# Loading and splitting the first w_in unit in two parts, and a new order of the first transfers

### Which function is being tuned?

```python
def reference(x, norm_mix_g, w_in, ...):
    xn = rmsnorm(h, norm_mix_g)                    # 256 x 1024
    z = xn @ w_in                                  # 1024 x 8192, one combined projection
    c_b, c_c, c_x, q, k, v, g_conv, g_attn = jnp.split(z, splits, axis=-1)
    y_conv = (c_b * short_conv(c_c * c_x, conv_w)) @ w_conv_out
    ...                                            # rope(q), rope(k), causal attention over 16 heads
    merged = jax.nn.sigmoid(g_conv) * y_conv + jax.nn.sigmoid(g_attn) * (attn @ w_attn_out)
    h = h + merged @ w_out
    hn = rmsnorm(h, norm_ffn_g).reshape(b * s, d)
    h = h + moe(hn, router_w, router_b, ...)       # top 4 of 32 experts, 12 MB of weights each
    return rmsnorm(h, norm_final_g)
```

### Which lines change?

Unit 0 is loaded by two transfers of four chunks each, the first right behind x, the second behind the table's identity and the gains. Unit 1 comes next, then the rest of the table, then units 2 to 7; the taps, the router's weights and bias and a gain vector follow behind the eight ring loads. ScalarE rounds and scales half a unit at a time, VectorE's first half of the low part of unit 0 is made in two quarters between the chunks of `a_lo`, and TensorE starts on the first quarter. The scaling of the router's weights on VectorE moves from ahead of unit 0 to unit 8.

```diff
@@ sync
+            def load_first_unit(half):
+                rows = slice(half * KH * P, (half + 1) * KH * P)
+                c0 = MIX_UNITS[0][2]
+                sp.dma_start(ring[:, 0, half * UNIT // 2:(half + 1) * UNIT // 2].rearrange("p (k n) -> p k n", k=KH),
+                             w_in[rows, c0:c0 + COLS].rearrange("(k p) n -> p k n", p=P)).then_inc(
+                                 (first_in, slot_in[0])[half], 16)
+
             for t in range(TT):
                 sp.dma_start(h_tok[:, t, :], x[t * P:(t + 1) * P, :]).then_inc(x_in[t], 16)
+            load_first_unit(0)
             sp.dma_start(tb("ident"), table[:, 0:P]).then_inc(ident_in, 16)
             sp.dma_start(g_mix[:], norm_mix_g).then_inc(gain_in, 16)
-            load_unit(0)
+            load_first_unit(1)
+            load_unit(1)
             sp.dma_start(tab[:, P:], table[:, P:]).then_inc(table_in, 16)
-            load_unit(1)
+            for n in range(2, RING):
+                load_unit(n)
             sp.dma_start(taps[:], conv_w).then_inc(small_in, 16)
             sp.dma_start(r_w[:], router_w.rearrange("(k p) e -> p k e", p=P)).then_inc(small_in, 16)
             sp.dma_start(r_b[:], router_b.partition_broadcast(P)).then_inc(small_in, 16)
             sp.dma_start(g_col[:], norm_ffn_g.rearrange("(k p) -> p k", p=P),
                          allow_slow_non_contiguous=True).then_inc(small_in, 16)
-            for n in range(2, N_MIX):
+            for n in range(RING, N_MIX):
@@ tensor, project(n)
-                pe.wait_ge(lo_dve, n + 1)
+                pe.wait_ge(*((lo_first, 1) if n == 0 else (lo_dve, n + 1)))
...
                 for k in range(KC):
                     if n == 0:
                         pe.wait_ge(x_lo_ready, k + 1)
+                    if n == 0 and k == 2:
+                        pe.wait_ge(lo_dve, 1)
@@ scalar
-            wait_unit(act, 0)
             for half in range(2):
                 cols = slice(half * (UNIT // 2), (half + 1) * (UNIT // 2))
+                act.wait_ge((first_in, slot_in[0])[half], 16)
                 act.copy(w_hi[0][:, cols], ring[:, 0, cols]).then_inc(hi_first if half == 0 else hi_done, 1)
-            for c in range(KC):
-                act.wait_ge(x_flipped, c + 1)
-                act.activation(a_hi[:, c, :], ps[:, c, 0:SEQ], ACT.Copy,
-                               scale=g_mix[:, c:c + 1]).then_inc(a_hi_ready, 1)
+                for c in range(half * KH, (half + 1) * KH):
+                    act.wait_ge(x_flipped, c + 1)
+                    act.activation(a_hi[:, c, :], ps[:, c, 0:SEQ], ACT.Copy,
+                                   scale=g_mix[:, c:c + 1]).then_inc(a_hi_ready, 1)
@@ vector
-                dve.wait_ge(*((hi_first, 1) if n == 0 else (hi_done, n + 1)))
+                dve.wait_ge(hi_done, n + 1)
...
-            lo_half(0)
             dve.wait_ge(gain_in, 16)
+            dve.wait_ge(hi_first, 1)
             for c in range(KC):
+                if c % 2 == 0 and c < KH:
+                    cols = slice(c * COLS, (c + 2) * COLS)
+                    dve.tensor_tensor(w_lo[0][:, cols], ring[:, 0, cols], w_hi[0][:, cols].bitcast(F32),
+                                      ALU.subtract).then_inc(lo_first if c == 0 else lo_dve, 1)
                 dve.wait_ge(a_hi_ready, c + 1)
...
             dve.wait_ge(table_in, 16)
-            dve.wait_ge(small_in, 16 * 4)
-            dve.tensor_tensor(r_w[:], r_w[:], g_col[:].unsqueeze(2).to_broadcast([P, KC, EXPERTS]),
-                              ALU.mult).then_inc(router_ready, 1)
             for n in range(N_MIX):
                 name, i, _ = MIX_UNITS[n]
+                if n == ATTN_FROM - PER_GROUP:
+                    dve.wait_ge(small_in, 16 * 4)
+                    dve.tensor_tensor(r_w[:], r_w[:], g_col[:].unsqueeze(2).to_broadcast([P, KC, EXPERTS]),
+                                      ALU.mult).then_inc(router_ready, 1)
```

More of the change, by code:

```diff
@@ L292, in build @@
         slot_in = [sem(f"slot_in{i}") for i in range(RING)]
+        first_in = sem("first_in")
+        lo_first = sem("lo_first")
         unit_used = sem("unit_used")
```

### What did one profiled run look like?

The page is one execution under the profiler, slowest core; times in us unless marked ns, Lnnn a source line. Parts: engine busy times, 40 slices in busy tenths (PEclk is TensorE's granted clock), DMA queues, the critical chain, the costliest instruction groups (busy, mean ns, idle before and its releaser), DMA issues.

```text
span 1230.5 us, 14432 instructions
## 1 busy us (share of the span) xinstructions
PE 1194.2 (97%) x6200; PEld 601.8 (49%) x6200; DVE 331.8 (27%) x649; ACT 297.6 (24%) x486; POOL 155.3 (13%) x60
## 2 busy tenths in 40 slices
PE   8999999999999999999999999999999999999995
PEld 8989888787333333433333333343333333333332
DVE  4737932353111112211211111211121111111113
ACT  5856544433111111111111111111111111111112
POOL 3563366762000000000000000000000000000000
PEclk9999999999999999999999999999999999999998
DMA  9965345679899999999999999999999999999993
GB/s 275 323 183 170 111 142 200 239 266 370 353 431 426 427 429 427 428 427 427 428 426 429 427 428 427 427 427 428 428 427 429 426 428 428 428 428 426 428 428 156
DMA packets 65379, 454.10 MB, mean 369 GB/s; under 512 B 6528, under 2 KB 27136, under 8 KB 40736
## 3 DMA queue, kind: packets, MB, share of 16 engines
q1 hardware_dynamic: 65312, 453.14, 90.2%
HBM read 452.07 MB, written 1.05 MB: 368 GB/s over the span
## 4 chain that ended last, share of the span: by engine, by line
PE 73%; DMA 19%; DVE 3%; ACT 2%; SPq 1%; POOL 1%; issue 1%; DVEq 0%; ACTq 0%
PE ps L839 27%; DMA buffer<-in_w_gate_up 18%; PE ps L892 16%; PE ps L660 10%; PE ps L637 6%; PE ps L786 3%; PE ps L804 2%; PE ps L806 2%; PE ps L833 2%; PE ps L877 1%; ACT area_b L1097 1%; PE ps L798 1%; DMA ring<-in_w_in 1%; DVE w_lo L1138 1%; POOL w_lo L547 1%
## 5 line engine op out<-in xcount | busy, mean ns | idle before, releaser
L839 PE MATMUL ps<-buffer,area_b 128*64 128x512 f32 x2048 | 463.1, 598 | 14.3 <-DMA buffer<-in_w_gate_up 14.3
L839 PEld LDWEIGHTS ps<-buffer,area_b 128*64 128x64 f32 x2048 | 140.7, 137 | 304.7 <-issue 272.0
L892 PE MATMUL ps<-buffer,area_b 128*64 128x512 f32 x1024 | 228.5, 599 | 3.7
L547 POOL TENSOR_TENSOR w_lo<-ring,w_hi 128x1024 fp32r<-128x1024 f32 x44 | 140.2, 3187 | 132.8 <-ACT w_hi L946 120.1
L1375 DVE TENSOR_SCALAR area_a<-ps 128x512 f32<-128x512 f32 x32 | 22.1, 692 | 449.0 <-PE ps L839 449.0
L892 PEld LDWEIGHTS ps<-buffer,area_b 128*64 128x64 f32 x1024 | 71.0, 138 | 135.7 <-issue 126.7
L1391 DVE SCALAR_TENSOR_TENSOR y_lo<-ps,w_slot,y_hi 128x512 fp32r<-128x512 f32 x64 | 48.1, 751 | 273.8 <-ACT y_hi L1103 242.6
L946 ACT CAST w_hi<-ring 128x2048 fp32r<-128x2048 f32 x43 | 82.1, 1910 | 98.3 <-PE ps L660 61.3
L637 PE MATMUL ps<-a_hi,w_hi 128*128 128x256 f32 x320 | 92.4, 289 | 4.3 <-DVE a_lo L1251 3.6
L637 PE MATMUL ps<-a_lo,w_hi 128*128 128x256 f32 x320 | 91.3, 285 | 0.0
L637 PE MATMUL ps<-a_hi,w_lo 128*128 128x256 f32 x320 | 91.2, 285 | 0.0
(11 more groups left out here) (155 smaller groups left out, 1017.0 us busy)
## 6 DMA issues: line engine op xcount, KB each, us to landing
buffer<-in_w_gate_up SPq DMA_DIRECT2D x128, 2048.0 KB, 31.2
buffer<-in_w_down SPq DMA_DIRECT2D x64, 2048.0 KB, 32.6
ring<-in_w_in SPq DMA_DIRECT2D x32, 1024.0 KB, 6.3
ring<-in_w_conv_out SPq DMA_DIRECT2D x4, 1024.0 KB, 5.1
ring<-in_w_attn_out SPq DMA_DIRECT2D x4, 1024.0 KB, 5.0
ring<-in_w_out SPq DMA_DIRECT2D x4, 1024.0 KB, 5.0
h_tok<-in_x SPq DMA_DIRECT2D x2, 512.0 KB, 4.1
out_hidden<-area_a SPq DMA_DIRECT2D x4, 256.0 KB, 2.6
```

The lines of the kernel that those rows point to most:

```text
L547: pool.tensor_tensor(w_lo[n % AHEAD][:, UNIT // 2:], ring[:, n % RING, UNIT // 2:], w_hi[n % AHEAD][:, UNIT // 2:].bitcast(F32), ALU.subtr ...
L839: mm = pe.matmul(ps[h * SLOTS:(h + 1) * SLOTS, GATE + b, :], xg_t[:, 2 * (u % 2) + r2, (u // 2) * SLOTS:(u // 2 + 1) * SLOTS], buffer_of(i ...
L892: return pe.matmul(ps[h * SLOTS:(h + 1) * SLOTS, Y0 + n, :], act_t[:, r2, v * SLOTS:(v + 1) * SLOTS], buffer_of(it, GU_UNITS + v)[:, lo:lo ...
```

### How fast was the old version?

| | |
|---|---|
| time, median of 3 runs | 1231.6 us (1230.04 to 1234.18) |
| the profiled execution | 1232.32 us, span 1230.5 us |
| granted TensorE clock, mean | 0.994 |
| PE busy | 1194.2 us (97%) |
| DVE, ACT, POOL busy | 331.8, 297.6, 155.3 us |
| DMA | 454.10 MB, mean 369 GB/s |
| chain that ended last | PE 73%, DMA 19%, DVE 3%, ACT 2% |

### What was predicted before the run?

TensorE, almost never idle from the first projection, was taken as the bound. Open were 3.6 + 1.7 + 0.7 = 6.0 us; a 0.8 us gap and 0.2 us late start left 5.0 net: 1226.8 us, between 1223.8 and 1230.2.

### Faster or slower?

New time over old: 0.9966, so close to no change.

The kernel after takes 1227.23 us (median of 11 runs, 1226.01 to 1229.53) against 1231.6 us before (1228.88 to 1234.18, 11 runs); the ratio is 0.9966, 95% interval 0.9956 to 0.9976, so 4.2 us less (3.0 to 5.4). 4.8 us were forecast. The profiled execution took 1227.23 us with a span of 1225.5 us; PE is busy 1192.9 us (97%), DVE 330.0, ACT 297.7 and POOL 154.8 us, and the mean clock is 0.995: nothing in these sums tells of the change. It is seen in the first 35 us.

A forecast was written before the change was run, and what follows sets the result against it.

The forecast's parts named there:

- The front gap: Between flips and unit 0: TensorE idles 3.58 us; with halves, about 0.8 us plus 0.2 us of late start.
- The clock: Behind the front gap: TensorE runs 5.30 us at a mean clock of 0.68, losing 1.7 us more.
- The late load as a term of 0.7 us: Unit 2, issued at 14.09 us behind the small vectors, leads to unit 3's start at 34.38; only 0.7 us is its.
- The router scaling goes where VectorE has room: In the mixing stage, behind the front: the moved scaling finds room on VectorE; no size given.
- The experts just start earlier: Expert stage: weights at 428 GB/s, TensorE busy 784 of 800 us; the stage only starts earlier.
- The end: Whole kernel: 1226.8 us, between 1223.8 and 1230.2; chance of faster by over 0.3% 0.66.
- The rival: Front: ring loads crowd first transfers, identity and gains land late, clock low again, 1233 us; no chance of its own given.

The follow-up runs named there:

- the halves alone: The kernel after with the transfers in the order of before and the router scaling back ahead of unit 0; ratio 0.9988 (0.9977 to 1.0000).
- the order alone: The kernel before with the new order of transfers, unit 0 whole right behind x, and the router scaling at unit 8; ratio 0.9975 (0.9964 to 0.9986).

### Why was the prediction right, and where it was not?

The main cause of the gain: TensorE's first projection starts 3.9 us earlier (10.84 instead of 14.71 us), because half a unit and the rounding of half a unit suffice for it, and from 14.73 us on it doesn't run dry, because units 2 to 7 are issued from 7.13 us on instead of from 14.09 us behind four small vectors (the taps, the router's weights and bias, and a gain vector). Each gives about half of the gain at the first score of the attention. With the whole change the score comes 4.66 us earlier (90.97 to 86.31); with the halves alone it came 2.14 us earlier (time 0.9988 of before), with the order alone 2.44 us (0.9975). In the final time the order alone (0.9964 to 0.9986) is not told apart from the whole change (0.9966, 0.9956 to 0.9976), and the halves alone reach up to no gain (0.9977 to 1.0000). With the whole change in place except that the small vectors stood ahead of unit 2 again, the score came 2.30 us later than in the kernel before (1.0009), although the first product still ran at 10.99 us; part of that loss has another cause, told below.

- **The front gap.** The prediction had the first product at about 11.3 us and a gap of 0.8 us ahead of the fifth chunk until 15.0. Measured: 10.84, 0.78 us and 14.73. The mechanism is right, and so is the gap. The start was 0.5 us better than forecast: the first half had landed by 8.07 us, not near 9, and the first product runs just ahead of the end of the flips (11.09) instead of 0.2 us behind it.
- **The clock.** It took 1.7 us for the stretch at a clock of 0.68 behind the gap and expected it back. The clock is 1.00 there now. That the gap was its cause was shown by the kernel before with the gap filled by eleven matmuls that nobody reads: 1.00 as well, with 47 matmuls instead of 32 from 14.7 to 20 us, although unit 0 began only 0.33 us earlier than before. The Trainium skill, "TensorE: Matmul & The Clock Gate", Part 1, describes an array that drops to 1.2 GHz, half its rate, after standing idle and returns when it is busy; the trace agrees: behind the gap of 3.58 us the kernel before runs at 0.50 from 16 to 18 us, and at 1.00 again from 20 us on.
- **The late load as a term of 0.7 us: the step that was misjudged.** The prediction added the gap, the clock and the late unit 2 and gave the last 0.7 us. The sum was right because the change takes away all three: unit 3 starts 5.1 us earlier (29.3 instead of 34.38 us), where 5.0 were forecast. But the 0.7 us is only what shows while the other two hide the rest. In four traces unit 3 starts 10.7 us behind the landing of unit 2, and the first score 56.6 us behind that: 23.68, 34.38 and 90.97 us in the kernel before, 23.75, 34.45 and 91.05 in its second profile, 21.55, 32.24 and 88.83 with the halves alone, 21.26, 31.95 and 88.54 with the gap filled. So in these kernels a faster front gains at the score only what the landing of unit 2 gains. With the halves alone the first product came 3.70 us earlier, but the landing, and with it the score, only 2.1 us. In the kernel with the whole change and the small vectors early, TensorE waited 4.66 us ahead of unit 2 and then ran 6.7 us at a clock of 0.65. About 2.1 of the 4.66 us are not the load's: GpSimd began its half of the low part 0.05 us ahead of VectorE, whose half then took 3.37 us instead of 1.23. All four vectors are moved in smaller pieces (a row of the router's weights has 128 bytes), and the trace agrees: of the 2329 packets from 13 to 17 us in the kernel before, 2088 are under 512 bytes, and the stream collapses there; no run here changed the size of the pieces or told the four vectors apart.
- **"The router scaling goes where VectorE has room": missed.** At unit 8 it takes 0.42 us, but it makes VectorE start its next low part at 65.91 us, 0.10 us behind GpSimd, and then it takes 3.42 us instead of 1.23. TensorE waits, and the four v units take 22.30 us instead of 21.79 (22.31 with the order alone, which has the scaling there too; 21.79 with the halves alone, which has not). That is why 5.18 us gained at the first v unit (58.09 instead of 63.27) are 4.66 at the score. The new place may cost more where unit 2 is late: in the four traces with the scaling at unit 8 GpSimd also goes first at unit 2, in the four with it at its old place VectorE does; no run moved the scaling alone.
- **"The experts just start earlier": right in direction, loose in what carries it.** The 4.66 us hold up to the first expert. There the clock is low in either kernel, and where it falls differs: 0.50 from 320 to 325 us in the kernel after, 0.66 from 325 to 330 before. The first expert's down projection ends 3.37 us earlier. TensorE then carries that lead from expert to expert, 27.90 us each, and waits for no weights until 922 us; there the stream, with 29.4 us an expert, takes over, and the 30th expert begins its down projection 2.8 to 3.1 us earlier (against two profiles of the kernel before). From 340 us on the weights come at 428 GB/s without a pause, and a delay of 6.0 us put into the ninth expert had no effect on the time (ratio 0.9967). So the end follows the stream. The stream still had room from 320 to 340 us (318 GB/s in the kernel after), where it depends on buffers that TensorE releases, so what was gained up to there is what can reach the end; that last step is read from the traces and was not tried by itself. TensorE's 784 busy of 800 us don't tell who sets the end.
- **The end.** 4.8 us were forecast, 4.2 us (3.0 to 5.4) measured. The single profiles differ by 3.3 us or 5.0 us, by which profile of the kernel before is taken; part of that is the last expert of the first one, whose last 16 gate and up matmuls took 5.35 us instead of 3.65.
- **The rival** (the ring loads crowd the first transfers, identity and gains land late) exists in another form, through what stands ahead of them in the queue: with the whole of unit 0 ahead of them the flips waited 2.04 us and the rounding 2.82 us. With half a unit ahead, the flips waited for nothing but `n_tok`, and the rounding 0.71 us for the gains.

### What carries over to other kernels?

A wait that ends last hides the others: price a late load by when the consumer would want it once the earlier gap is gone, and not by the wait that the trace shows now. Issue what is wanted first in pieces just large enough to start on, keep the tiny vectors that unblock the first step behind no more than one such piece, and put small-piece transfers that nobody needs soon behind the loads that fill the ring. Before crediting an engine with the end of a long stage by its busy share, ask what runs without a pause there, since a delay can vanish behind it. Where two engines share a step and take turns, look which one starts first: a small operation moved elsewhere can turn the order round.

### What did the runs show of the hardware?

VectorE and GpSimd, when both subtract for `w_lo`, do not share time: the one that starts first runs at its own speed and the other is held until it is done. From the kernel with the halves alone, VectorE 0.05 us ahead:

```profile
23.49 1.23 DVE L1150 TENSOR_TENSOR w_lo<-ring,w_hi 128x1024 fp32r<-128x1024 f32 x1 [3.27 <-ACT w_hi L958]
...
23.54 3.43 POOL L557 TENSOR_TENSOR w_lo<-ring,w_hi 128x1024 fp32r<-128x1024 f32 x1 [3.59 <-ACT w_hi L958]
```

With GpSimd 0.05 us ahead, in the kernel that has the whole change but the small vectors early, it is 3.37 us for VectorE and 2.34 us for GpSimd. So 0.1 us between the two starts costs 2.1 us on VectorE, which feeds TensorE first. The Trainium skill, "SBUF — State Buffer", section "SBUF: two separate sides", describes a port pair that the two engines lock for a whole instruction, the loser being blocked and not slowed; the four durations agree.

For a tiny transfer its place in the queue counts more than its size. Gains of 4 KB took 4.0 to 5.0 us to land behind x and the identity (four profiles), 5.4 to 5.9 us behind half a unit more (three), and 7.7 us behind a whole one (one), and the identity of 64 KB just ahead of them 4.2, 5.7 to 6.2 and 8.1 us. And SyncE was held 5.46 us at the issue of a bias of 16 KB in the kernel before, 2.72 us in the kernel after at another place: the length of an issue depends on where it stands among the others, and is not the cost of that transfer alone.
